# Where the buffers begin: H, U and B at 0 and the split weights at 64 within 128 bytes, instead of all at 32

## The chip, the cores and the metric

The kernel runs on one core of one Trainium2 chip. The metric is the device time of one execution in microseconds, as the median of the runs shown. A core has a matrix engine (TensorE; PE in the profile, its weight loads PEld), a vector engine (VectorE, DVE), a scalar engine (ScalarE, ACT), GpSimd (POOL), and SyncE (SP), which issues most DMA. They work from one on-chip memory of 128 partitions; an address below is a byte offset within a partition.

## The reference

Two transformer-like blocks act on 256 tokens of width 2048, in float32, one after the other. Cut to the large products, which carry nearly all of the work:

```python
# first block
z = rmsnorm(x, g_mix) @ w_in                     # 2048 -> 10248: conv, attention, gates
x = x + (gc * conv_branch + ga * attn_branch) @ w_mix_out
u = square(relu(rmsnorm(x, g_mlp) @ w_ff1))      # 2048 -> 8192
x = rmsnorm(x + u @ w_ff2, g_final)              # 8192 -> 2048
# second block
h = rms_norm(x, norm_mix_g) * (1 + scale_m) + shift_m
proj = h @ w_in                                  # attention and a state-space mixer
x = x + gate_m * (concat([attn, ssm]) @ w_out)
h = rms_norm(x, norm_ffn_g) * (1 + scale_f) + shift_f
x = x + gate_f * conv_ffn(h, w_up, w_down)       # 2048 -> 11264, 5632 -> 2048
out = rms_norm(x, final_norm_g)
```

Between them lie a depthwise convolution, an eight-head attention with forget gates, a second attention with a relative bias, a state-space scan of 16 heads, and the modulation vector (silu(c) @ w_ada).

## The kernel before

Activations are kept transposed: a chunk is 128 channels in the partitions by 256 tokens. Each float32 operand of a large product is split into a high and a low part of the faster matmul type float32r. For the activations, H, U and B hold for each of 16 chunks the high part in columns 0 to 255 and the low part in columns 256 to 511. For the weights, DMA from SP brings pieces of up to 1024 columns into w_raw (four slots; `piece`, L225), ACT casts them into w_hi (L788, in `cast_high`), and DVE subtracts into w_lo (L1305, in `split_low`). So w_raw, w_hi and w_lo are 4 slots of 4096 bytes each, and a weight tile of 128 x 128 is 512 bytes of a slot.

`unit` (L308) makes one block of 128 outputs. For each chunk it issues a high matmul, with weights from w_hi and all 512 columns of the chunk as the moving operand, and a low matmul, with weights from w_lo and the first 256 columns. The order is turned round at every second chunk, so that two chunks give high, low, low, high. All matmuls go through the helper `mm` (L301). The operand that streams through the engine's array is called the moving operand, the one that is loaded ahead of it the weights; each matmul has one load of weights, which runs beside the matmul ahead of it.

Other forms of the same product are `joined_unit` (L344), which uses matmuls of 256 columns alone so that both halves add up in place, `pair_high_first` (L404), also with 256 columns, and `first_pair` (L359). `narrow` (L450) makes two small projections: it streams the 16 chunks of H, 512 columns each, through weights of 16 columns (the first, tensor slices wf) and of 32 columns (the second, wdt). Both kinds of weights lie in the tensor wn. `keep_warm` (L303) issues matmuls that compute nothing needed.

The engines are ordered by semaphores written out by hand; the matrix engine waits for `w_split` before each piece, and for `bank_read` before it overwrites a bank of its accumulator.

Tensors are placed one behind the other in the order in which `build` names them, each start rounded up to 32 bytes. U, G, Z and B are views at fixed offsets of one large tensor, the arena: U and G at `base`, Z and B at `base` + 32,768. In the compiled program the arena begins at byte 16,512, which is 129 x 128. Within 128 bytes the starts are:

```
               before   after the change
U, B (and G, Z)   32        0
X                 32        0
H                 32        0
w_raw             32       64
w_hi              32       64
w_lo              32       64
ada_w, scratch    32       64
con, ones          0       32
wn                96        0
```

wn begins at byte 226,016 before. A chunk of H, U or B is 2048 bytes, so each of its high parts begins at the same offset within 128 as the tensor itself, and so do its low parts (1024 bytes further) and each weight tile.

Of the kernel before, what the change touches and what calls it, by code (L numbers as in the profile page):

```python
# [20 lines left out]
F32 = mybir.dt.float32  # L21
# [4 lines left out]
P = 128  # L26
T = 256
D = 2048
NC = D // P
# [58 lines left out]
Z_BLOCKS = 44  # L88
# [8 lines left out]
def build(nc, t):  # L97

    with ExitStack() as ctx:
        base = (nc.sbuf_base + 31) // 32 * 32 + 32  # L100
        ctx.enter_context(nc.sbuf_tensor("arena", [P, NC * 2 * T + Z_BLOCKS * T + 8], F32))

        def sb(name, shape, dt=F32):
            return ctx.enter_context(nc.sbuf_tensor(name, shape, dt))
# [14 lines left out]
        B = nc.alloc_sbuf_tensor_at("B", [P, NC, 2 * T], F32R, offset=base + NC * 2 * T * 4)  # L119
        X = sb("X", [P, NC, T])  # L120
        H = sb("H", [P, NC, 2 * T], F32R)
        w_raw = sb("w_raw", [P, 4, PIECE])
        w_hi = sb("w_hi", [P, 4, PIECE], F32R)
        w_lo = sb("w_lo", [P, 4, PIECE], F32R)
# [174 lines left out]
        def _(pe):  # L299
            def mm(out, lhsT, rhs, start, stop):  # L300
                return nc.tensor.matmul(out, lhsT, rhs, start=start, stop=stop, skip_group_check=True)  # L301
# [38 lines left out]
            def pair_of_units(pair, *args, **kwargs):  # L340
                for par in range(2):
                    unit(pair, par, *args, **kwargs)
# [61 lines left out]
            def pair_high_first(pair, operand_base, pool_base):  # L404
# [4 lines left out]
                for k in range(NC):  # L409
# [4 lines left out]
                    for par in range(2):  # L414
                        mm(out[par][:, 0:T], w_hi[:, 2 * par + h, lhs], H[:, k, 0:T], k == 0, False)
                        mm(out[par][:, T:2 * T], w_lo[:, 2 * par + h, lhs], H[:, k, 0:T], False, False)
                for k in range(NC):
# [5 lines left out]
                    for par in range(2):  # L423
                        end = mm(out[par][:, T:2 * T], w_hi[:, 2 * par + h, lhs], H[:, k, T:2 * T], False, k == NC - 1)
                        if k == NC - 1:
# [12 lines left out]

            pair_of_units(PAIR0["gate"], H, NC, "h_ready", CHUNKS["h1"])
            pair_of_units(PAIR0["gate"] + 1, H, NC)  # L440

# [5 lines left out]
            with pe.Fori(2, 8) as i:  # L447
                pair_of_units(PAIR0["gate"] + i, H, NC)

# [1766 lines left out]
```

## Time and profile before

| | us |
|---|---|
| median of 3 runs | 2510.4 |
| lowest, highest | 2509.26, 2510.41 |
| the profiled execution | 2512.08 |
| its span, first to last instruction | 2510.2 |
| matrix engine busy | 2488.5 (99%) |
| weight loads busy | 2164.7 (86%) |
| DVE busy | 1972.7 (79%) |
| ACT busy | 1265.8 (50%) |

The profile shows one execution. A matmul's record is longer than the time for which it holds the engine up, because matmuls overlap in the array; what one takes of the time is seen by the distance of its start from the next one's. The timeline merges neighbours of one kind into one row with a count. The granted clock is 1.00 of full speed nearly everywhere (mean 0.998).

### The profile page before, as it was taken

The page shows a single profiled execution, that of the slowest core. Times are in us where ns is not written, and L with a number is a line of the kernel's source. Part 1 is how long each engine was busy: PE and PEld are TensorE (multiplying, and loading weights), DVE is VectorE, ACT ScalarE, POOL GpSimd, SP SyncE. Part 2 cuts the span into 40 slices and gives each one's busy share as a digit, 9 for nine tenths or more (in the row PEclk, how much of TensorE's full clock was granted, in tenths as well). Part 3 has the DMA queues.
Part 4 walks back from the last instruction along what each step waited for, and adds up shares of the span by engine and source line. Part 5 has one row for each costly group of instructions (what it writes and reads, how often), then busy time and mean ns, then how long its engine had stood idle before and what let it go on. Part 6 is the DMA issues. An engine that isn't in the chain of part 4 may idle for free.

```text
span 2510.2 us, 46915 instructions
## 1 busy us (share of the span) xinstructions
PE 2488.5 (99%) x14373; PEld 2164.7 (86%) x14373; DVE 1972.7 (79%) x3113; ACT 1265.8 (50%) x2038; POOL 91.3 (4%) x109
## 2 busy tenths in 40 slices
PE   8999999999999999999999999999999999999998
PEld 7888888888888888888888888888888888888887
DVE  7778776689887887887888877776886886886886
ACT  5344445565554454444555555564544444445455
POOL 0000001000000000000000105300000000000000
PEclk9999999999999999999999999999999999999999
DMA  7786785557888888888888555545556556556554
GB/s 275 268 273 208 268 276 187 196 185 262 281 284 283 278 281 287 280 282 283 280 283 271 168 174 188 186 163 188 165 180 190 198 177 195 190 173 208 188 168 164
DMA packets 162668, 567.01 MB, mean 226 GB/s; under 512 B 18867, under 2 KB 19180, under 8 KB 162604
## 3 DMA queue, kind: packets, MB, share of 16 engines
q1 hardware_dynamic: 132428, 458.91, 55.0%
q10 hardware_dynamic: 27792, 101.20, 12.2%
q0 software_dynamic: 2384, 6.09, 0.9%
q8 instruction: 35, 0.57, 0.1%
q14 instruction: 29, 0.24, 0.0%
HBM read 563.70 MB, written 2.42 MB: 226 GB/s over the span
## 4 chain that ended last, share of the span: by engine, by line
PE 83%; DVE 1%; ACT 0%; issue 0%; DVEq 0%; ACTq 0%
PE bank L301 82%; DVE w_lo L1305 0%; ACT w_hi L788 0%; DVE scratch L1338 0%; PE bank L643 0%; PE bank L511 0%; DVE Z L2008 0%; ACT G L1117 0%; DVE scratch L1816 0%; PE bank L588 0%; DVE G L1788 0%; DVE scratch L1704 0%; PE bank L502 0%; ACT L1117 0%; ACT L827 0%
## 5 line engine op out<-in xcount | busy, mean ns | idle before, releaser
L301 PE MATMUL bank<-H,w_hi 128*128 128x512 f32 (+1 forms) x4480 | 1411.9, 394 | 12.1 <-DVE w_lo L1367 10.1
L1305 DVE TENSOR_TENSOR w_lo<-w_raw,w_hi 128x1024 fp32r<-128x1024 f32 (+2 forms) x898 | 1047.9, 1176 | 129.0 <-ACT w_hi L788 118.9
L301 PEld LDWEIGHTS bank<-H,w_lo 128*128 128x128 f32 x4416 | 832.6, 189 | 191.1
L788 ACT ACTIVATE w_hi<-w_raw 128x1024 fp32r<-128x1024 f32 (+2 forms) x898 | 876.2, 1013 | 15.5 <-PE bank L301 9.5
L301 PE MATMUL bank<-H,w_lo 128*128 128x256 f32 x4416 | 873.6, 279 | 0.0
L301 PEld LDWEIGHTS bank<-H,w_hi 128*128 128x128 f32 x4480 | 690.5, 189 | 17.8 <-issue 14.6
L301 PE MATMUL bank<-U,w_hi 128*128 128x512 f32 (+1 forms) x2011 | 626.4, 392 | 0.0
L818 ACT ACTIVATE scratch<-bank 128x256 f32<-128x256 f32 x355 | 136.2, 384 | 741.0 <-PE bank L301 740.7
L301 PEld LDWEIGHTS bank<-U,w_lo 128*128 128x128 f32 x1984 | 371.8, 188 | 83.8
L301 PE MATMUL bank<-U,w_lo 128*128 128x256 f32 x1984 | 395.5, 278 | 0.0
L301 PEld LDWEIGHTS bank<-U,w_hi 128*128 128x128 f32 x2011 | 308.5, 189 | 3.1 <-DVE w_lo L1305 0.2
L1311 DVE TENSOR_TENSOR scratch<-bank,scratch 128x256 f32<-128x256 f32 x307 | 129.6, 422 | 145.5 <-ACT scratch L818 145.2
L1324 DVE SCALAR_TENSOR_TENSOR ada_w<-ada_w,Z 128x1024 f32<-128x1024 f32 x192 | 233.8, 1218 | 0.8 <-DVE Z L1330 0.3
L301 PE MATMUL bank<-B,w_hi 128*128 128x512 f32 (+1 forms) x528 | 162.2, 389 | 0.0
L301 PEld LDWEIGHTS bank<-B,w_lo 128*128 128x128 f32 x512 | 95.7, 188 | 21.8
L818 ACT ACTIVATE scratch<-bank,mod 128x256 f32<-128x256 f32 x78 | 37.0, 474 | 135.0 <-PE bank L301 135.0
L301 PE MATMUL bank<-B,w_lo 128*128 128x256 f32 x512 | 101.0, 278 | 0.0
L1908 DVE SCALAR_TENSOR_TENSOR scratch<-bank,mod,scratch 128x256 f32<-128x256 f32 x78 | 37.6, 482 | 80.2 <-ACT scratch L818 80.2
L301 PEld LDWEIGHTS bank<-B,w_hi 128*128 128x128 f32 x528 | 80.3, 189 | 0.1
L1257 ACT ACTIVATE U<-scratch 128x256 f32 (+1 forms) x44 | 18.4, 418 | 114.0 <-DVE scratch L1977 114.0
L1252 ACT ACTIVATE scratch<-scratch 128x256 f32<-128x256 f32 x44 | 18.4, 418 | 84.0 <-DVE scratch L1954 84.0
L1951 DVE SCALAR_TENSOR_TENSOR scratch<-scratch,vec 128x255 f32<-128x255 f32 x88 | 42.6, 484 | 12.0 <-DVE scratch L1949 3.3
(243 smaller groups left out, 1118.9 us busy)
## 6 DMA issues: line engine op xcount, KB each, us to landing
w_raw<-in_w_ff SPq DMA_DIRECT2D x256, 512.0 KB, 5.1
ada_w<-in_w_ada ACTq DMA_DIRECT2D x192, 512.0 KB, 4.6
w_raw<-in_w_up SPq DMA_DIRECT2D x176, 512.0 KB, 4.2
w_raw<-in_w_z SPq DMA_DIRECT2D x96, 512.0 KB, 4.9
w_raw<-in_w_in SPq DMA_DIRECT2D x88, 512.0 KB, 4.2
w_raw<-in_w_gate SPq DMA_DIRECT2D x64, 512.0 KB, 4.5
w_raw<-in_w_down SPq DMA_DIRECT2D x64, 384.0 KB, 3.1
w_raw<-in_w_down SPq DMA_DIRECT2D x64, 320.0 KB, 3.4
```

Of the source, the lines that this page charges most:

```text
L301: return nc.tensor.matmul(out, lhsT, rhs, start=start, stop=stop, skip_group_check=True)
L788: A(w_hi[:, slot, 0:cols], w_raw[:, slot, 0:cols], ACT.Copy).then_inc(sem("w_high"), 1)
L818: A(half[par], src[:, T:2 * T], ACT.Copy, scale=scale).then_inc(sem("halves"), 1)
L1252: A(sig[0], conv[0], ACT.Sigmoid).then_inc(sem("up.sig"), 1)
L1257: A(ob(U, i, 0), wide[0], ACT.Copy).then_inc(sem("u_high"), 1)
L1305: TT(w_lo[:, slot, 0:cols], w_raw[:, slot, 0:cols], w_hi[:, slot, 0:cols].bitcast(F32), ALU.subtract)\
L1311: TT(out, bank[par + 2 * other][:, 0:T], half[par], ALU.add).then_inc(sem("bank_read"), 1)
L1324: STT(ada_w[:, par, :], ada_w[:, par, :], 1.0, c_rows[row], ALU.mult, ALU.mult, accum_out=ada_sum[:, bass.ds(chunk, 1)]).then_inc(sem("ada ...
L1908: STT(total[par], src[:, 0:T], mod[:, bass.ds(gate + block, 1)], half[par], ALU.mult, ALU.add)\
L1951: STT(conv[par][:, 1:T], u[:, 0:T - 1], V("ffn_w", 88 + m), conv[par][:, 1:T], ALU.mult, ALU.add)\
```

## The change

The arena begins where it did, but the views U, G, Z and B begin 32 bytes earlier in it, and the arena is 8 words shorter. Between H and w_raw a tensor of 48 words (192 bytes) is placed, which nothing reads or writes. No instruction differs but for addresses.

```diff
-        base = (nc.sbuf_base + 31) // 32 * 32 + 32
-        ctx.enter_context(nc.sbuf_tensor("arena", [P, NC * 2 * T + Z_BLOCKS * T + 8], F32))
+        base = (nc.sbuf_base + 31) // 32 * 32
+        ctx.enter_context(nc.sbuf_tensor("arena", [P, NC * 2 * T + Z_BLOCKS * T], F32))
...
         H = sb("H", [P, NC, 2 * T], F32R)
+        sb("spacing", [P, 48])
         w_raw = sb("w_raw", [P, 4, PIECE])
         w_hi = sb("w_hi", [P, 4, PIECE], F32R)
         w_lo = sb("w_lo", [P, 4, PIECE], F32R)
```

## Rows read from the trace of the kernel before

**Rows 1.** The page: span, busy time (share) xinstructions, chain that ended last by line.

```profile
span 2510.2 us, 46915 instructions
PE 2488.5 (99%) x14373; PEld 2164.7 (86%) x14373; DVE 1972.7 (79%) x3113; ACT 1265.8 (50%) x2038; POOL 91.3 (4%) x109
PE bank L301 82%; DVE w_lo L1305 0%; ACT w_hi L788 0%; DVE scratch L1338 0%; PE bank L643 0%; PE bank L511 0%; DVE Z L2008 0%; ACT G L1117 0%; DVE scratch L1816 0%; PE bank L588 0%; DVE G L1788 0%; DVE scratch L1704 0%; PE bank L502 0%; ACT L1117 0%; ACT L827 0%
```

**Rows 2.** Waits of the matrix engine: total us, times, longest us.

```profile
PE bank L301 <- DVE w_lo L1367: 10.1, 1, 10.1
PE bank L301 <- DVE w_lo L1305: 1.5, 3, 0.5
```

**Rows 3.** Groups by shape: line, engine, operation, xcount | busy us, mean ns | idle.

```profile
L301 PE MATMUL bank<-H,w_hi 128*128 128x512 f32 x4352 | 1386.5, 397 | 11.6 <-DVE w_lo L1367 10.1 <-DVE w_lo L1305 1.5
...
L301 PE MATMUL bank<-H,w_lo 128*128 128x256 f32 x4416 | 873.6, 279 | 0.0
...
L301 PE MATMUL bank<-U,w_lo 128*128 128x256 f32 x1984 | 395.5, 278 | 0.0
...
L301 PE MATMUL bank<-B,w_lo 128*128 128x256 f32 x512 | 101.0, 278 | 0.0
```

**Rows 4.** Timeline of PE near 800 us: start us, us, instructions merged.

```profile
800.47 0.63 PE L301 MATMUL bank<-U,w_hi 128*128 128x512 f32 x2
...
803.26 0.62 PE L301 MATMUL bank<-U,w_hi 128*128 128x512 f32 x2
```

**Rows 5.** Stretches: us, busy (xcount) by engine, clock, DMA share, GB/s; timeline at 1456.

```profile
1000.00:1250.00 250.00, 250.00 (x1437) 218.16 (x1436) 204.31 (x301) 120.85 (x185) 0.00 (x0) 1.00 0.84 282
2000.00:2250.00 250.00, 250.00 (x1437) 218.20 (x1436) 196.64 (x319) 120.67 (x185) 0.00 (x0) 1.00 0.58 185
1456.00:1460.00 4.00, 4.00 (x25) 3.51 (x24) 0.83 (x1) 0.00 (x0) 0.00 (x0) 1.00 0.52 188
...
1455.77 0.63 PE L301 MATMUL bank<-H,w_hi 128*128 128x512 f32 x2
...
1459.25 0.63 PE L301 MATMUL bank<-H,w_hi 128*128 128x512 f32 x2
```

**Rows 6.** Timeline of PE at the two small projections, and what follows each.

```profile
103.04 3.87 PE L301 MATMUL bank<-H,wn 128*16 128x512 f32 x16
106.75 0.40 PE L301 MATMUL bank<-H,w_hi 128*128 128x512 f32 x1
...
1450.90 3.87 PE L301 MATMUL bank<-H,wn 128*32 128x512 f32 x16
1454.61 0.39 PE L301 MATMUL bank<-H,w_hi 128*128 128x512 f32 x1
```

**Rows 7.** Groups by shape, weight loads alone.

```profile
L301 PEld LDWEIGHTS bank<-H,w_lo 128*128 128x128 f32 x4416 | 832.6, 189 | 191.1
...
L301 PEld LDWEIGHTS bank<-H,wn 128*32 128x32 f32 x16 | 1.7, 109 | 1.8
L301 PEld LDWEIGHTS bank<-H,wn 128*16 128x16 f32 x16 | 1.5, 95 | 2.0
```

**Rows 8.** Timeline of PE in a joined unit, matmuls of 256 columns alone.

```profile
1372.52 0.64 PE L301 MATMUL bank<-U,w_hi 128*128 128x256 f32 x4
1373.00 0.40 PE L301 MATMUL bank<-U,w_lo 128*128 128x256 f32 x2
1373.24 0.64 PE L301 MATMUL bank<-U,w_hi 128*128 128x256 f32 x4
```

**Rows 9.** Timeline of PE at the start.

```profile
10.64 0.63 PE L301 MATMUL bank<-H,w_lo 128*128 128x256 f32 x2
...
13.20 0.63 PE L301 MATMUL bank<-H,w_lo 128*128 128x256 f32 x2
```

**Rows 10.** Groups by shape: the split of the weights on DVE and the cast on ACT.

```profile
L1305 DVE TENSOR_TENSOR w_lo<-w_raw,w_hi 128x1024 fp32r<-128x1024 f32 x770 | 935.9, 1224 | 121.6 <-ACT w_hi L788 116.3
...
L788 ACT ACTIVATE w_hi<-w_raw 128x1024 fp32r<-128x1024 f32 x770 | 781.7, 1051 | 15.5 <-PE bank L301 9.5 <-DMA w_raw<-in_w_up 3.4 <-DMA w_raw<-in_w_gate 1.9
```

## The prediction

> **What bounds the kernel now.** I read the page's busy shares and its chain first: the matrix engine is busy for 2488.5 of 2510.2 us, and 82% of the chain that ended last is one line, the matmul helper L301 [rows 1]. Then the waits of that engine: its longest is 10.1 us for the very first split weights, and the next, for all split weights of the rest of the kernel, is 1.5 us in three places [rows 2]. So weights arrive in time, whatever DMA, ACT and DVE do, and the time is the sum of what the matmuls take one behind the other.
>
> That sum has a repeated piece. For each two chunks the helper issues high, low, low, high: 512 + 256 + 256 + 512 = 1536 columns. The timeline shows one such pattern each 0.697 us (800.47 to 803.26 is four of them) [rows 4]. At the upper of the engine's two clock levels, 2.4 GHz, 1536 columns are 640 ns; the pattern loses 57 ns, 8.9%. There are 4416 + 1984 + 512 = 6912 low matmuls [rows 3], so 3456 patterns, and the loss adds up to 3456 x 57 ns = 197 us of the span. This is the only large thing that an address could touch, and the question is whether these 57 ns come from where the buffers begin.
>
> **What the change moves.** No instruction is added, removed or reordered, no wait and no queue changes; the tensor "spacing" is never written. Only starts move. By the sizes, the arena (19,456 words, 608 x 128 bytes), X and H are whole multiples of 128 bytes, so U, B and H go from 32 to 0 within 128, and w_raw, w_hi and w_lo from 32 to 64. All of them lie on the same 32 now; afterwards the moving operand and the weights are 64 apart.
>
> **Part 1, moving operand against weight load.** The idea that would make this pay: while one matmul streams its columns, the next weights are read from the same memory, and equal offsets make the two collide. The trace has three places that speak to it.
> First, the two small projections stream the same H at 32, but with weights of 16 and of 32 columns from another tensor, wn. They take (106.75 - 103.04)/16 and (1454.61 - 1450.90)/16, both 231.9 ns per 512 columns [rows 6], against 213.3 at 2.4 GHz: 8.7% lost, as in the pattern. Yet their loads are short: a load takes 95 ns for 16 columns, 109 for 32 and 189 for 128 [rows 7], so (189 - 95)/112 = 0.84 ns per column and 13, 27 and 107 ns of reading. A loss caused by the load would shrink with it by 8 and by 4; it doesn't shrink. And in the second projection each slice of wn begins at 96 within 128, exactly 64 from H (wn lies at byte 226,016, slices of 128 bytes), in the first the slices alternate between 64 away and equal. The distance that the change sets up is there already, and it buys nothing.
> Second, the patterns before 15.7 us take 1.28 us (10.64 to 13.20 is two) [rows 9], which is 1536 columns at 1.2 GHz, the lower level, with nothing lost. There a moving column takes 0.83 ns and a weight column 0.84: both streams step together at equal offset for the whole load, the worst phase if equal offsets collide.
> Third, the bound. Three times 231.9 ns is 695.7 ns for 1536 columns; the pattern with full loads takes 697. So all that 128-column loads cost beyond short ones is some 1.3 ns per pattern, 3456 x 1.3 = 4.5 us in all. That is the most the change can win by parting the two streams: 0.2%.
> The Trainium skill, "TensorE: Matmul & The Clock Gate", section "Step-by-step: what each phase is for", says that moving operand and weight load have independent read ports and don't steal from each other; by it this part is 0 instead of at most 4.5 us, and the short-load rows above lean to it.
>
> **Part 2, the start of the moving operand itself.** All matmuls of this type in the trace start at 32 within 64 bytes, so none shows what a start at 0 does. I bound it. With a fixed cost f per matmul and a rate r per column, 4f + 1536r = 697 and f + 512r = 231.9 [rows 4, 6] give r = 0.450 ns and f = 1.3 ns. A better or worse start can touch the fixed part: 4 x 3456 x 1.3 ns = 18 us. That is one end, a gain of 18 us (2492). The other end is a start that costs as much again, a loss of 18 us (2528). The rest, 0.450 against 0.417 ns per column, is a steady rate over 256 to 512 columns, and a stream passes all offsets within 128 bytes 8 to 16 times, wherever it began. I take 0, since the rows give f at 1.3 ns only, and nothing says that it is an alignment's.
>
> **Part 3, the other engines.** If the moving operand collided with DVE, ACT or DMA, the pattern would breathe with them. It doesn't: from 1455.77 to 1459.25, with ACT idle and DVE nearly so, five patterns take 3.48 us, 0.696 each; the stretches 1000 to 1250 and 2000 to 2250 have DMA at 0.84 and at 0.58 and the same 1437 matmuls [rows 5]. So moving against them is worth at most 1 ns per pattern, 3.5 us. The split reads w_raw and w_hi and writes w_lo (1224 ns on DVE, 1051 on ACT) [rows 10]; these three move together, so their distance stays 0. The tensors behind them shift by 160 bytes and the arena's by 32; if that made the weights' way slower, nothing is late before the cover of [rows 2] is gone: DVE has 250 - 204 = 46 us free in 250 [rows 5], so its 1224 ns would have to grow by a fifth. I take 0.
>
> **Sum.** The profiled execution took 2512.08 us with 1.9 us around its span; the median is 2510.4, 1.7 lower. Of its 2512.08, part 1 takes off 0 to 4.5, where I take 1 because the short-load rows leave little; parts 2 and 3 give 0. That is 2511 on the profiled execution and, 1.7 lower, 2509 as a median.
>
> **Rivals.** (a) The loss of 57 ns is an alignment's after all, of the moving operand's absolute start (part 2 has no row at 0). For it: the loss exists only at 2.4 GHz, where reading is fastest, and every lossy row starts at 32. Against: it is a rate, not a start. The whole gain would be 197 us, 2313. Next late then would be the weights: DVE at 204/250 = 82% would go to 204/230 = 89%, DMA from 0.84 to 0.91, so little of it would be taken back, and I put the rival at 2313 to 2350.
> By the Trainium skill, same page, section "Back-to-back issue gap" (columns/2.4 plus 2.5 ns), the pattern would be 650 ns, and 3456 x 47 = 162 us would be open: 2348. The trace differs, with 697 ns.
> (b) Slower: the loads get longer. The low matmul is the tight place: with highs at 231.9, a low in the pattern takes (697 - 464)/2 = 116.6 ns, and 107 ns of load for the next weights must fit under it. Where 256-column matmuls follow each other, with a full load each, they take 120 ns (six from 1372.52 to 1373.24) [rows 8], so the load is near to setting the pace there. If streams 64 apart meet at times when equal ones don't, and a load grows by more than 116.6 - 107 = 9.6 ns, the low waits for it. Priced by the 120 ns rows: 3.4 x 6912 = 23.5 us, 2534. Against: the second projection is 64 apart and no slower [rows 6], though its loads are short.
> (c) The change doesn't do what it says, if the placement rounds other than I worked out: then nothing changes, and it falls in with the forecast.
>
> **How the numbers follow.** What a measurement of this kernel can tell from no change is about 0.2%, 5 us. Within it: 0.61, the forecast (2505 to 2515, with c). A small gain, part 2's 18 us or some of it: 0.08. Rival a: 0.15, because no row at 0 excludes it. Slower: 0.16, of which 0.12 by rival b or part 2's loss up to 2536, and 0.04 beyond. So faster 0.23, same 0.61, slower 0.16. The range from 2490 to 2536 holds 0.61 + 0.08 + 0.12 = 0.81 and leaves out rival a.
>
> **What would show it.** Right: patterns in the timeline of the changed kernel still 0.697 us apart, the projections still 231.9 ns, the early patterns 1.28 us. If the patterns shrink and the projections don't, the load was the cause and part 1's bound is wrong. If both shrink together, it is the start of the moving operand (rival a). If only runs of 256 columns grow past 120 ns and the lows past 117, it is rival b. If waits for w_lo appear on the matrix engine, part 3 is wrong. What would make the forecast wrong is above all that the steady rate depends on the start.

## The result

The changed kernel takes 2489.2 us (2487.9 to 2489.6, four runs) against 2510.4; the ratio is 0.9914 with an interval of 0.9897 to 0.9931. The forecast was 2509, no change that can be told, with a range from 2490 to 2536: the kernel became faster by 0.9%, and the time lies just under the range. The profiled execution took 2489.22 us, with a span 22.8 us shorter than that of the profiled execution before.

The page of the changed kernel (all lines of code are one further down, so L302 is the L301 of before), and the waits of its matrix engine, which answer [rows 1, 2]:

```profile
span 2487.4 us, 46915 instructions
PE 2465.1 (99%) x14373; PEld 2161.3 (87%) x14373; DVE 1971.3 (79%) x3113; ACT 1263.9 (51%) x2038; POOL 93.9 (4%) x109
...
PE bank L302 <- DVE w_lo L1368: 9.4, 1, 9.4
PE bank L302 <- DVE w_lo L1306: 1.5, 3, 0.6
```

The instructions are the same in number, DVE and ACT are as busy as before within 2 us, and the waits have not moved by more than a microsecond. The matrix engine is busy for 23.4 us less. So the gain is in the matmuls themselves. The timeline of PE near 800 us and the two stretches of [rows 4, 5]:

```profile
799.03 0.62 PE L302 MATMUL bank<-U,w_hi 128*128 128x512 f32 x2
...
799.73 0.62 PE L302 MATMUL bank<-U,w_hi 128*128 128x512 f32 x2
...
800.41 0.62 PE L302 MATMUL bank<-U,w_hi 128*128 128x512 f32 x2
```

```profile
1000.00:1250.00 250.00, 250.00 (x1450) 220.03 (x1450) 207.72 (x305) 122.81 (x190) 0.00 (x0) 1.00 0.84 285
2000.00:2250.00 250.00, 250.00 (x1451) 220.03 (x1450) 197.04 (x321) 121.35 (x189) 0.00 (x0) 1.00 0.59 186
```

Patterns now alternate: one of 0.70 us, one of 0.68 (in the starts of single matmuls 696 and 684 ns), so 1.38 us for two, 0.690 each, where each took 0.697. In both stretches some 1450 matmuls go through in 250 us instead of 1437, with DMA at 0.84 and at 0.59. The prediction counted 3456 patterns by the lows; the trace has 3370 complete ones, as the other lows stand in other orders. Matched one by one, the 3278 of them that take less than 0.73 us in both traces are 6.5 ns shorter on average, 21.3 of the 22.8 us. Another 0.7 us is that the first matmul starts earlier, at 9.4 us. The small projections, and a joined unit, which answer [rows 6, 8]:

```profile
101.93 3.87 PE L302 MATMUL bank<-H,wn 128*16 128x512 f32 x16
105.64 0.39 PE L302 MATMUL bank<-H,w_hi 128*128 128x512 f32 x1
...
1436.82 3.84 PE L302 MATMUL bank<-H,wn 128*32 128x512 f32 x16
1440.50 0.40 PE L302 MATMUL bank<-H,w_hi 128*128 128x512 f32 x1
...
1358.66 0.63 PE L302 MATMUL bank<-U,w_hi 128*128 128x256 f32 x4
...
1360.08 0.63 PE L302 MATMUL bank<-U,w_hi 128*128 128x256 f32 x4
```

The projections take 3.71 us as before and 3.68 (3.71 before); twelve matmuls of 256 columns take 1.42 us, 118 ns each instead of 120. The patterns shrank and the projections hardly did: of the signs that the prediction listed, this is the one that puts the cause with the loads, and against its own bound. It is a sign and no proof, since wn moved too (from 96 to 0 within 128); the experiments have to show it.

### The profile page after: what moved, and what is told of

It reads as the page before. It is cut to its first block, busy times and chain, and to the rows that moved or that the text cites. A ratio compares the mean times of both kernels' runs of the same rounds, so it can differ in the third digit from the quotient of the medians.

```text
span 2487.4 us, 46915 instructions
## 1 busy us (share of the span) xinstructions
PE 2465.1 (99%) x14373; PEld 2161.3 (87%) x14373; DVE 1971.3 (79%) x3113; ACT 1263.9 (51%) x2038; POOL 93.9 (4%) x109
## 4 chain that ended last, share of the span: by engine, by line
PE 82%; DVE 2%; ACT 0%; issue 0%; DVEq 0%; POOL 0%; ACTq 0%; POOLq 0%
PE bank L302 82%; DVE w_lo L1306 0%; DVE Z L1666 0%; DVE H L1675 0%; ACT w_hi L789 0%; DVE scratch L1339 0%; PE bank L644 0%; PE bank L512 0%; DVE Z L2009 0%; ACT G L1118 0%; DVE scratch L1817 0%; PE bank L589 0%; DVE G L1789 0%; DVE scratch L1705 0%; PE bank L503 0%
## 5 line engine op out<-in xcount | busy, mean ns | idle before, releaser
L302 PE MATMUL bank<-H,w_hi 128*128 128x512 f32 (+1 forms) x4480 | 1395.5, 391 | 11.5 <-DVE w_lo L1368 9.4
L302 PEld LDWEIGHTS bank<-H,w_lo 128*128 128x128 f32 x4416 | 832.0, 188 | 178.4
L302 PE MATMUL bank<-H,w_lo 128*128 128x256 f32 x4416 | 876.6, 279 | 0.0
L302 PEld LDWEIGHTS bank<-H,w_hi 128*128 128x128 f32 x4480 | 686.6, 188 | 17.2 <-issue 13.7
L302 PE MATMUL bank<-U,w_hi 128*128 128x512 f32 (+1 forms) x2011 | 619.3, 389 | 0.0
L302 PEld LDWEIGHTS bank<-U,w_lo 128*128 128x128 f32 x1984 | 371.6, 188 | 78.6
L302 PE MATMUL bank<-U,w_lo 128*128 128x256 f32 x1984 | 396.9, 279 | 0.0
L302 PEld LDWEIGHTS bank<-U,w_hi 128*128 128x128 f32 x2011 | 306.5, 188 | 2.8 <-DVE w_lo L1306 0.2
L302 PE MATMUL bank<-B,w_hi 128*128 128x512 f32 (+1 forms) x528 | 160.2, 386 | 0.0
L302 PEld LDWEIGHTS bank<-B,w_lo 128*128 128x128 f32 x512 | 95.6, 188 | 20.3
L302 PE MATMUL bank<-B,w_lo 128*128 128x256 f32 x512 | 101.3, 279 | 0.0
L302 PEld LDWEIGHTS bank<-B,w_hi 128*128 128x128 f32 x528 | 79.9, 188 | 0.1
```

## The experiments

Theory A is that the distance between the moving operand and the weights counts, theory B that the start of the moving operand does, theory C that the start of the weights does. From here on a distance is the start of the weights less the start of the moving operand, taken within 256 bytes. Before the change it is 0; after it, H begins 128 and w_hi 64 bytes past a multiple of 256, so what the change calls 64 within 128 bytes is a distance of 192.

**All at 0.** The spacing is taken out, so that the distance is 0 again, with the moving operand at 0.

```diff
-        sb("spacing", [P, 48])
```

> The kernel after without the tensor spacing: H, U, B and the three weight tensors all begin at 0 within 128 bytes (distance 0, moving operand at 0). Theory A, the distance between moving operand and weights is what counts: patterns of 0.697 us everywhere, as before, and 2510 us. Theory B, the moving operand's own start at 0 is what counts: the gain stays, patterns that alternate between 0.684 and 0.696, 2489 us. Theory C, the weights' own start at 64 counts: 2510 us as by A, and the next run tells A and C apart.

**Moving operand at 32, distance 64.** The kernel before with 16 words behind H.

```diff
         H = sb("H", [P, NC, 2 * T], F32R)
+        sb("spacing", [P, 16])
```

> The kernel before with a tensor of 16 words behind H: H, U and B stay at 32, the weight tensors begin at 96 (distance 64, but both off the multiples of 64). Theory A (distance): patterns of 0.684 and 0.696 in turn and 2489 us. Theory B (moving operand at 0) and C (weights at 64 within 128): 0.697 and 2510 us. The distance is 64 here, within 256 bytes too, where the kernel after has 192; if only distances within 128 count, this is the same.

**Moving operand at 32, distance 192.** The same with 48 words.

```diff
         H = sb("H", [P, NC, 2 * T], F32R)
+        sb("spacing", [P, 48])
```

> The kernel before with 48 unused words behind H: H, U and B stay at 32 within 128, the weights begin 192 bytes further within 256 (64 within 128, as in the kernel with 16 words). Theory A128, the distance counts within 128 bytes: the same as with 16 words, 0.693 us per pattern and 2499 us. Theory A256, it counts within 256 bytes, and the moving operand's own start doesn't count: 0.690 and 2489 us, as the kernel after.

The timelines of PE near 800 us, in the order of the three kernels (all at 0, 16 words, 48 words):

```profile
800.34 0.63 PE L301 MATMUL bank<-U,w_hi 128*128 128x512 f32 x2
...
802.43 0.63 PE L301 MATMUL bank<-U,w_hi 128*128 128x512 f32 x2
```

```profile
799.60 0.62 PE L302 MATMUL bank<-U,w_hi 128*128 128x512 f32 x2
...
802.37 0.62 PE L302 MATMUL bank<-U,w_hi 128*128 128x512 f32 x2
```

```profile
799.19 0.62 PE L302 MATMUL bank<-U,w_hi 128*128 128x512 f32 x2
...
801.95 0.62 PE L302 MATMUL bank<-U,w_hi 128*128 128x512 f32 x2
```

Three patterns in 2.09 us, four in 2.77, four in 2.76. Over a whole trace, without the 90 or so patterns over 0.72 us, the means are 696.8, 693.5 and 690.3 ns, with 696.8 for the kernel before and 690.3 for the kernel after.

| kernel | moving at | distance | us | ratio to before (interval) |
|---|---|---|---|---|
| all at 0 | 0 | 0 | 2509.95 | 0.9999 (0.999 to 1.0009) |
| 16 words | 32 | 64 | 2499.12 | 0.9955 (0.9939 to 0.9972) |
| 48 words | 32 | 192 | 2488.65 | 0.9913 (0.9896 to 0.9929) |
| after | 0 | 192 | 2489.18 | 0.9914 (0.9897 to 0.9931) |

So B falls with the first row: the moving operand at 0 brings nothing. C falls with the third, which has the gain with the weights at 96 within 128. And the distance does not count within 128 bytes, as the change has it: 64 and 192 differ by 10 us. A distance of 64 brings about half of what 192 brings, where theory A in its first form had forecast the whole.

**Four distances in one kernel.** The kernel with all at 0, where each slot of w_hi and w_lo gets 8 unused words behind it.

```diff
-        sb("spacing", [P, 48])
         w_raw = sb("w_raw", [P, 4, PIECE])
-        w_hi = sb("w_hi", [P, 4, PIECE], F32R)
-        w_lo = sb("w_lo", [P, 4, PIECE], F32R)
+        w_hi = sb("w_hi", [P, 4, PIECE + 8], F32R)[:, :, 0:PIECE]
+        w_lo = sb("w_lo", [P, 4, PIECE + 8], F32R)[:, :, 0:PIECE]
```

> H, U and B at 0; no spacing; each of the four slots of w_hi and w_lo is followed by 8 unused words, so that slots 0 to 3 begin 0, 32, 64 and 96 within 128 away from the moving operand. One run shows four distances. Theory A: the patterns of slot 0 take 0.697 us, those of slot 2 alternate 0.684 and 0.696 (mean 0.690), and 1 and 3 show whether 32 and 96 are good or bad. Theory B: all four slots are alike with a mean of 0.690.

It took 2519.4 us, 9 more than before, with a mean of 699.9 ns per pattern. The patterns follow a cycle of 16, which is four pieces: 700 700 700 698, 696 711 707 702, 693 693 694 700, 705 699 697 699 ns. So the pace depends on the slot, as by A, and by B it would not. The distances are not the four of the expectation: with the longer slots w_lo begins 16,512 bytes behind w_hi, which is 128 past a multiple of 256, so that the four pieces have (w_hi, w_lo) at (0, 128), (32, 160), (64, 192) and (96, 224). The table of all pairs further down gives 700.0, 707.1, 693.3 and 693.8 ns for these. The first three are near what the cycle shows; the last is not reached within its piece. A slot has no single value, as it takes some patterns to settle after a change of distance. This run alone would not give the cost of a distance.

**Distance, start and length of the load, each by itself.** Behind the end of the kernel after, groups of matmuls with chosen starts are added. In the cut below, m is the start of the moving operand, r the distance, size the columns moved and cols the columns of the weights; `quads` makes 16 patterns, `alone` matmuls of one kind, and `mark` the one-column matmul between groups.

```diff
+            def quads(m, r, r_low=None, still=False):
+                mark()
+                a, b = shift(m, r), shift(m, r if r_low is None else r_low)
+                for n in range(32):
...
+            def alone(m, r, size, cols, count):
```

> The kernel after with matmuls added behind its end that compute nothing needed, in groups: 16 patterns (high, low, low, high) each, with the start of the moving operand and its distance to the weights chosen by group; then groups of 32 matmuls of 512 columns and of 64 of 256 columns with weights of 128, 64, 32 and 16 columns. Between the groups stands one matmul of one column. A group of patterns at 0.697 takes 11.15 us, at 0.690 it takes 11.04. Theory A: the time of a group depends on the distance alone, with 0 slow and 64 fast, and goes down with shorter weights where the distance is bad. Theory B: it depends on the start of the moving operand alone. By the step of the prediction that failed, the 512-column groups with short weights take 231.9 ns per matmul at any distance, 7.42 us a group.

In groups of patterns the time per pattern, once settled, is 696.7 ns at distance 0, 702.7 at 32, 693.3 at 64, 703.3 at 96, 696.7 at 128, 706.7 at 160, 690.0 at 192, 693.3 at 224; 256, 320, 384 and 448 repeat 0, 64, 128 and 192 within 1 ns. Starts of the moving operand at 0, 32, 64 and 128 give the same for one distance (690.0 to 690.2 at 192). So the real stages run at what their distance gives in the groups, and the distance counts within 256 bytes. Using one and the same chunk throughout changes nothing either (696.7 and 693.3 at 0 and 64).

Now the groups of one kind. The timeline of PE; each group is one row, and the one-column matmul behind it shows where it ends. In order: 512 columns with weights of 128 columns at distance 0 and at 64, with weights of 16 columns at 0 and at 64; then 256 columns with weights of 128 at 0 and at 64, and with weights of 16 at 0 and at 64:

```profile
2868.86 7.52 PE L302 MATMUL bank<-H,w_hi 128*128 128x512 f32 x32
2876.22 0.28 PE L302 MATMUL bank<-ones 128*128 128x1 f32 x2
...
2884.04 7.71 PE L302 MATMUL bank<-H,w_hi 128*128 128x512 f32 x32
2891.59 0.28 PE L302 MATMUL bank<-ones 128*128 128x1 f32 x2
...
2952.40 7.58 PE L302 MATMUL bank<-H,w_hi 128*16 128x512 f32 x32
2959.82 0.28 PE L302 MATMUL bank<-ones 128*128 128x1 f32 x2
2959.95 7.57 PE L302 MATMUL bank<-H,w_hi 128*16 128x512 f32 x32
2967.36 0.28 PE L302 MATMUL bank<-ones 128*128 128x1 f32 x2
2967.50 7.91 PE L302 MATMUL bank<-H,w_hi 128*128 128x256 f32 x64
2975.25 0.28 PE L302 MATMUL bank<-ones 128*128 128x1 f32 x2
...
2983.19 7.53 PE L302 MATMUL bank<-H,w_hi 128*128 128x256 f32 x64
2990.55 0.28 PE L302 MATMUL bank<-ones 128*128 128x1 f32 x2
...
3013.86 7.63 PE L302 MATMUL bank<-H,w_hi 128*16 128x256 f32 x64
3021.32 0.28 PE L302 MATMUL bank<-ones 128*128 128x1 f32 x2
3021.46 7.70 PE L302 MATMUL bank<-H,w_hi 128*16 128x256 f32 x64
3029.00 0.28 PE L302 MATMUL bank<-ones 128*128 128x1 f32 x2
```

From the start of a group to the row behind it: for 512 columns 7.36 and 7.55 us with full loads, 7.42 and 7.41 with loads of 16 columns; for 256 columns 7.75 and 7.36 with full loads, 7.46 and 7.54 with loads of 16. Full loads feel the distance, by 2.6% and by 5%, and in opposite directions: 0 is good for 512 columns and 64 for 256. Short loads don't feel it beside streams of 512 columns, and feel it by 1% beside streams of 256. And the 512-column group with full loads at distance 0 is faster than the one with short loads: 226.7 ns per matmul once settled against 231.7. The short load is no floor. Its 231.7 ns, 231.9 in [rows 6], is the number that the prediction took as one.

**The two weights apart.** Groups of patterns again, with the distances of w_hi and w_lo chosen one by one.

> The kernel after with groups of 16 patterns behind its end, as in the first probe; now the distances of w_hi and of w_lo to the moving operand are chosen one by one, each in 8 steps of 32 bytes within 256 (64 groups), and some more at odd multiples of 16. Theory A256: the groups with equal distances repeat what the first probe showed (696.7 ns at 0, 702.7 at 32, 693.3 at 64, 690.0 at 192). If both loads cost something of their own, the time is a sum of a part by w_hi's distance and one by w_lo's; the first probe has (0,64) at 700.0 and (64,0) at 713.3, against 696.7 and 693.3 for equal ones, and by a sum these would have to be as much in all: so I expect no such sum, and places below 690. The floor that the 512-column groups show at distance 0 (226.7 ns) and the 256-column groups at 64 (113.3 ns) would be 680 ns for a pattern, 17/16 of 640.

The timeline of PE, one-column matmuls ahead of and behind three groups, (w_hi, w_lo) at (0, 0), (64, 0) and (192, 192):

```profile
2481.20 0.28 PE L302 MATMUL bank<-ones 128*128 128x1 f32 x2
...
2492.57 0.28 PE L302 MATMUL bank<-ones 128*128 128x1 f32 x2
...
2664.11 0.28 PE L302 MATMUL bank<-ones 128*128 128x1 f32 x2
...
2675.72 0.28 PE L302 MATMUL bank<-ones 128*128 128x1 f32 x2
...
3099.18 0.28 PE L302 MATMUL bank<-ones 128*128 128x1 f32 x2
...
3110.46 0.28 PE L302 MATMUL bank<-ones 128*128 128x1 f32 x2
```

11.37, 11.61 and 11.28 us. All 64 pairs, in ns per pattern from the starts of matmuls 9 to 57 of each group (rows: distance of w_hi, columns: of w_lo):

```
           0     32     64     96    128    160    192    224
    0  696.7  700.4  700.0  700.0  700.0  700.0  693.3  700.0
   32  701.9  703.0  696.7  703.3  701.7  707.1  701.7  702.8
   64  713.3  700.0  693.3  700.0  700.0  713.3  693.3  697.8
   96  700.0  700.0  700.0  703.3  700.0  700.0  706.1  693.8
  128  706.7  700.0  706.7  700.0  698.4  702.2  705.0  699.3
  160  703.3  705.9  706.7  699.8  708.3  706.7  697.2  700.0
  192  698.3  700.3  702.9  693.4  699.9  706.7  690.0  696.7
  224  693.3  700.0  706.7  693.3  697.2  700.0  700.0  693.4
```

It is no sum of a part by row and one by column: (0, 0) and (64, 64) are good, (0, 64) is middling, and (64, 0) is with (64, 160) the worst. The place of the kernel after, (192, 192), is the best of the 64; no pair goes below it, though I had expected that some would. The place of before is better than the average: 52 of the other 63 pairs are slower, so most of the places that the change could have chosen would have cost time. That it hit the best one is luck, as nothing in its reason, 64 within 128 bytes, tells 192 from 64.

**The worst pair in the real stages.** w_hi at 64, w_lo at 0.

```diff
-        sb("spacing", [P, 48])
+        sb("spacing", [P, 16])
...
+        sb("spacing2", [P, 48])
         w_lo = sb("w_lo", [P, 4, PIECE], F32R)
```

> The kernel after with w_hi 64 and w_lo 0 bytes (within 256) away from H, U and B. The grid of the probe gives 713.3 ns per pattern for this pair of distances, its slowest. Theory A256 (the two distances within 256 set the pace): the patterns of the real stages take 713 too, and the kernel 3456 x 16.6 ns = 57 us more than before, some 2567 us. Rival: what the groups show holds only without the work of the other engines; then 697 to 700 ns and 2510 to 2520 us.

2558.0 us in one execution, 48 more than before, and in the timeline of PE:

```profile
799.40 0.63 PE L303 MATMUL bank<-U,w_hi 128*128 128x512 f32 x2
...
802.25 0.64 PE L303 MATMUL bank<-U,w_hi 128*128 128x512 f32 x2
```

The loads of the lows in the same trace (count, busy us, mean ns, idle us):

```profile
L303 PEld LDWEIGHTS bank<-H,w_lo 128*128 128x128 f32 x4416 | 829.3, 188 | 203.3
```

Four patterns in 2.85 us, 713 ns each, as in the group. The forecast of 57 us was too high: over the whole trace the mean is 712.3 ns, there are 3370 patterns and not 3456, and those under 0.73 us add 51 us; the rest of the trace gives back some us, which is not followed up here. A load takes 188 ns, as it does in the kernel after and within 1 ns of before [rows 7]: the patterns are longer, the loads are not. So the distances alone move this kernel over 2.8%, from 2489 to 2558, with every instruction the same.

**Another order, with distances for it.** Since highs alone are fastest at 0 and lows alone at 64, a piece now issues first its highs, then its lows. For (0, 64) the 48 words ahead of w_raw are taken out as well, and 16 words are placed ahead of w_lo.

```diff
                     for c in range(n):
...
-                        if c % 2 == 0:
-                            high(c)
-                            end = low(c)
-                        else:
-                            low(c)
-                            end = high(c)
+                        high(c)
+                    for c in range(n):
+                        end = low(c)
```

> In unit, the matmuls of a piece are put in another order: first the highs of all its chunks, then the lows. w_hi lies at distance 0, w_lo at 64. The groups of one kind alone took 226.7 ns for 512 columns at distance 0 and 113.3 for 256 at 64, 680 ns for the work of a pattern. If that holds in blocks of 8: 680 to 683 ns per two chunks, 10 x some 3300 = 33 us less than the kernel after, 2456. Rival: turning from highs to lows costs what the distance saves (each turn some 5 ns or more), or the stages wait more for operands at their start: 2480 to 2500.

> The same order, with the distances of the kernel after (192 for both). Groups of one kind alone took 915.5/4 = 228.9 ns and 471.2/4 = 117.8 ns there: 693.4 ns for two chunks, 3.4 more than the patterns of the kernel after. So 11 us more, 2500. If this gains as much as the one with 0 and 64, it is the order alone that counts.

> The kernel after with groups behind its end: blocks of 8, 4 or 2 highs and as many lows, at six pairs of distances; then highs alone and lows alone at 8 distances each. By the groups of one kind: 680 ns per two chunks at (0, 64) for blocks of 8, if turning costs nothing; 693.4 at (192, 192); at (0, 0) 453.3 + 240 = 693.3; at (64, 64) 466.7 + 226.7 = 693.3. For blocks of 2 each turn weighs four times as much as for 8, so the difference between them prices a turn.

Both were misses, in opposite ways: 2505.1 us at (0, 64), where 2456 was expected, ratio to before 0.998 (0.9971 to 0.999), and 2486.9 at (192, 192), where 2500 was expected, ratio 0.9908 (0.9892 to 0.9925). The timelines of PE near 800 us, first (0, 64), then (192, 192):

```profile
803.44 1.11 PE L302 MATMUL bank<-U,w_lo 128*128 128x256 f32 x8
804.38 2.00 PE L302 MATMUL bank<-U,w_hi 128*128 128x512 f32 x8
```

```profile
801.12 1.11 PE L302 MATMUL bank<-U,w_lo 128*128 128x256 f32 x8
802.07 2.00 PE L302 MATMUL bank<-U,w_hi 128*128 128x512 f32 x8
803.90 1.07 PE L302 MATMUL bank<-U,w_lo 128*128 128x256 f32 x8
804.81 1.99 PE L302 MATMUL bank<-U,w_hi 128*128 128x512 f32 x8
```

At (0, 64) the lows take 0.94 us for eight, 117.5 ns each, though lows alone at 64 take 113.3. At (192, 192) one block of lows takes 0.95 us and the next 0.91, at one and the same distance; in the whole trace 360 blocks of eight take the long time and 325 the short one. So one distance has more than one steady pace, and which it is depends on what ran ahead. The groups say the same: in blocks of 8, lows at 192 run at 113.3 ns each in one block, and alone at 117.8; at (0, 0) a block of highs needs five matmuls, 234 236 228 232 231 ns, before it runs at 227. Blocks of 2 are the patterns again, and take the same time at equal distances (696.7, 690.0 and 693.3 ns at (0, 0), (192, 192) and (64, 64)), but at (0, 64) 706.7 instead of 700.0. The price of a turn can't be told from these groups, as the pace carries over.

**Which stream does a load meet?** Behind the end, blocks of 8 at the 64 pairs of distances, and groups in which the moving operand begins at 0 and 64 in turn.

> The kernel after with groups behind its end: first blocks of 8 highs and 8 lows at 8 x 8 pairs of distances. Known are (192, 192) with 11.12 us a group, (0, 64) with 11.21, (192, 64) with 11.09; the best that the one-kind groups allow is 16 x 680 ns = 10.88. Then four groups that ask which matmul a load of weights meets: the moving operand begins at 0 and 64 in turn, and the weights keep the good distance either to the moving operand of their own matmul or to that of the matmul before, under which they are loaded. Theory E, a load collides with the stream under which it runs: 64 matmuls of 256 columns take 113.3 ns each (7.36 us a group) with the distance 64 kept to the matmul before, and 117 to 120 (7.5 to 7.75) with it kept to their own; 32 of 512 columns at distance 0 take 226.7 each (7.37) against 229 to 233 (7.4 to 7.55). Rival: what counts is the distance to the own matmul: the other way round.

The timeline of PE, the two groups of 256 columns: distance 64 kept to the matmul of the weights' own, then to the matmul before it:

```profile
3212.32 7.84 PE L302 MATMUL bank<-H,w_hi 128*128 128x256 f32 x64
3220.00 0.28 PE L302 MATMUL bank<-ones 128*128 128x1 f32 x2
3220.14 7.92 PE L302 MATMUL bank<-H,w_hi 128*128 128x256 f32 x64
3227.89 0.28 PE L302 MATMUL bank<-ones 128*128 128x1 f32 x2
```

7.68 and 7.75 us, both slow; the 512-column groups took 7.50 and 7.55. Neither theory holds: once the start of the moving operand changes from one matmul to the next, the good pace is gone whichever distance is kept. What a load collides with, if it collides at all, stays open. Among the blocks, w_hi at 192 with w_lo at 64 is the fastest pair, 11.09 us a group, and none comes near 10.88.

**That pair in the real stages.** The blocks of highs and lows, with 48 words ahead of w_raw and 32 ahead of w_lo.

> Blocks of highs and lows in unit, with w_hi at distance 192 as in the kernel after, and w_lo at 64, the fastest pair of the block groups (11.09 us a group against 11.12 to 11.17 at (192, 192)). If the groups carry over, as they did for the patterns: 0.2 to 0.7% off the 2486.9 us of the blocks at 192 for both, 2470 to 2482. Rival: the stages settle into another pace than the groups do, as the blocks at (0, 64) did: 2487 or more.

2481.6 us, ratio 0.9885 (0.9868 to 0.9901): the fastest of all, 7.5 us under the kernel after and within the forecast. In the timeline of PE the blocks of lows now have the short pace, as 656 of 695 have in the whole trace:

```profile
800.62 2.00 PE L303 MATMUL bank<-U,w_hi 128*128 128x512 f32 x8
802.46 1.07 PE L303 MATMUL bank<-U,w_lo 128*128 128x256 f32 x8
803.37 2.00 PE L303 MATMUL bank<-U,w_hi 128*128 128x512 f32 x8
```

0.91 us for eight lows, and 2.75 us for eight chunks, 0.688 for two.

## Why the prediction was wrong

**What bounds the kernel** was right: nearly all of every gain and loss that was followed is in the matmuls of the pattern, and the waits stay where they were.

**Part 1 failed at its third place, the bound.** It took the 231.9 ns of a 512-column matmul with a short load as what the stream costs without a load, and so 4.5 us as the most that parting the streams could win, of which the sum took 1. Moving the weights away from the moving operand won 21 us: with all at 0 the kernel takes 2509.95 us, and at distance 192, with the moving operand at 32 as before, 2488.65. The runs show that a full load can make the stream faster than a short one does (226.7 against 231.7 ns at distance 0), so the short-load rows bound nothing from below. That 695.7 and 697 ns lie so close was chance: at distance 0 highs alone gain 5.0 ns by the full load, and lows alone lose 3.3 by it (120.0 against 116.7). The lowest pace seen is 226.7 ns for 512 columns and 113.3 for 256, both 17/16 of the time at 2.4 GHz. That would be 680 ns per pattern, 17 ns below before and 57 us over 3370 patterns, against the 4.5 of the bound; no order tried here reaches it, and the change won 21.

Its first place misread its own rows for the same cause. That the second projection, 64 apart, gains nothing was true, and says nothing about full loads: beside 512 columns the distance makes no difference with loads of 32 or 16 columns, and with 128 it does. The argument that a loss by loads must shrink with the load took for granted that the two costs add.

Its second place, no loss in the early patterns at 1.2 GHz, was a true row used for a case that it doesn't cover: no loss at the lower clock doesn't show that there is none at 2.4 GHz, where the runs show one. (The profile gives the granted clock of 10.5 to 13.2 us as 1.00; that this stretch is at the lower level is read off its pace alone.)

The sentence of the Trainium skill that it leaned to ("TensorE: Matmul & The Clock Gate", "Step-by-step: what each phase is for": loads don't take read bandwidth from the running matmul) doesn't fit these runs, if it is read as the prediction read it, that the place of the weights costs the stream nothing: it changes the pace of a pattern from 690 to 713 ns. The measurement decides. Whether it is read bandwidth that is lost, no run here shows.

**Part 2** (0 for the start itself) was right for multiples of 32 bytes: at equal distance, 32 and 0 give 2488.65 and 2489.18 us. **Part 3** was right: 1450 and 1451 matmuls beside two loads of DMA, and the same waits. The groups behind the kernel's end give the same paces without the kernel's other work.

**The range.** That the time lies within 1 us of its fast end is chance: that end stood for a fixed cost of the moving operand's start, and the kernel with all at 0 shows none (2509.95 us).

**The rivals.** Rival a, the start of the moving operand, is refuted by the kernel with all at 0. Rival b named the right resource, the load of weights under a matmul, and the right side of the range for a wrong distance: with (64, 0) the kernel does get slower, by 48 us, twice what b put on it. Its mechanism, loads that grow, is not what happened: they take 188 ns there too. No rival was what happened, a gain by distance in steps of some nanoseconds. The forecast would have had to give part 1 a price from both sides, and the rows had one: the joined units' 120 ns with full loads lie 3.4 ns over the low of a pattern, so there was a cost of loads that the bound didn't know. The groups of 256 columns at distance 0 show the same cost.

**What stays open** is the mechanism. Shown is that the pace depends on the distances of the two weight tensors to the moving operand within 256 bytes, on the order of matmuls, on the length of the loads, and on what ran ahead, since at one distance more than one pace can hold on. Why these distances are good is not shown, nor what the last 1/16 is, which no distance removed.

## What to carry to other kernels

If matmuls run back to back at the upper clock and still take some per cent more than their columns, try the distance between the weights and the moving operand within 256 bytes; here it was worth from -0.9% to +1.9% with no other change, and no rule predicted which distance is good, so measure them in groups appended to the kernel, which foretold the real stages within 1 ns per pattern where they had the same order of matmuls. Groups of one kind alone did not: they gave 680 ns for highs and lows in blocks at (0, 64), and the real stages took 696. After each change of order among the matmuls the best distance has to be looked for anew. And a shorter variant of an operation is not a floor for the longer one until a run has shown that the costs add.

## What the runs showed of the hardware that was not expected

- Streaming alone at the upper clock settles at 226.7 ns for 512 and 113.3 ns for 256 columns of this type at best, 17/16 of the time of one column per cycle of 2.4 GHz; the early patterns, 1536 columns in 1.28 us, take exactly one cycle of 1.2 GHz per column.
- A weight load of 128 columns ahead of each matmul made a stream of 512-column matmuls 2.2% faster than one of 16 columns did, at distance 0, and 0.7% slower at 64 (906.7 and 933.3 against 926.7 ns for four).
- At one distance the same matmuls have two paces: blocks of eight lows at 192 take 0.95 and 0.91 us in turn.
- An offset of 16 bytes in the start of the moving operand, at an equal distance, is felt where 32 is not: patterns at distance 0 took 700.0 ns instead of 696.7, at 64 690.0 instead of 693.3, at 192 700.0 instead of 690.0.
